# Taking both parts of an operand in one 512-column product, and adding the halves afterwards

**Trace summary.** The page is one execution under the profiler, slowest core; times in us unless marked ns, Lnnn a source line. Parts: engine busy times, 40 slices in busy tenths (PEclk is TensorE's granted clock), DMA queues, the critical chain, the costliest instruction groups (busy, mean ns, idle before and its releaser), DMA issues.

```text
span 1033.8 us, 18077 instructions
## 1 busy us (share of the span) xinstructions
PE 956.2 (92%) x7302; PEld 902.1 (87%) x7302; DVE 586.8 (57%) x1237; ACT 541.2 (52%) x920; POOL 655.6 (63%) x314
## 2 busy tenths in 40 slices
PE   4789999996989799999999978989999999999996
PEld 3789999985778589999999967878889999999996
DVE  5856667657877555666652158764434656666211
ACT  5346555554454457666655554344544676566432
POOL 6454354534445367888878764755656978888881
PEclk9889999988989989999999979999999999999998
DMA  9332323232232226555545934534425656555531
GB/s 287 118 123 83 122 83 123 82 111 74 68 116 82 81 97 214 188 198 170 187 160 178 209 83 122 156 90 122 124 82 174 213 168 202 183 192 166 184 113 41
DMA packets 169426, 143.88 MB, mean 139 GB/s; under 512 B 15232, under 2 KB 167040, under 8 KB 169344
## 3 DMA queue, kind: packets, MB, share of 16 engines
q1 hardware_dynamic: 167840, 140.41, 44.1%
q10 hardware_dynamic: 1504, 2.33, 0.7%
HBM read 141.68 MB, written 1.05 MB: 138 GB/s over the span
## 4 chain that ended last, share of the span: by engine, by line
PE 72%; DVE 16%; ACT 7%; issue 4%; DMA 0%; POOL 0%; ACTq 0%; DVEq 0%; SPq 0%
PE bank L1054 70%; DVE m_cv L1568 2%; ACT w_high L1307 2%; ACT L1307 1%; DVE sco L1568 1%; DVE H L1568 1%; DVE hg_qdec L1562 1%; DVE relu L1565 1%; DVE m_SEG L1565 1%; DVE hg_q L1568 1%; DVE XL L1568 1%; DVE m_Y L1568 1%; DVE hg_state L1568 0%; DVE m_pad L1562 0%; DVE m_MT L1568 0%
## 5 line engine op out<-in xcount | busy, mean ns | idle before, releaser
L2045 POOL TENSOR_TENSOR w_low<-w_raw,w_high 128x1024 fp32r<-128x1024 f32 (+3 forms) x270 | 631.1, 2361 | 302.8 <-ACT w_high L1307 302.6
L1054 PE MATMUL bank<-XH,w_high 128*128 128x256 f32 (+3 forms) x1480 | 444.2, 300 | 15.1 <-ACT XH L1307 9.3
L1054 PE MATMUL bank<-XH,w_low 128*128 128x256 f32 (+3 forms) x1480 | 426.8, 288 | 3.0 <-DVE w_low L1562 3.0
L1054 PE MATMUL bank<-XL,w_high 128*128 128x256 f32 (+3 forms) x1480 | 426.8, 288 | 1.0 <-DVE XL L1568 0.9
L1307 ACT ACTIVATE w_high<-w_raw 128x1024 fp32r<-128x1024 f32 (+4 forms) x274 | 266.5, 1014 | 97.0 <-PE bank L1054 95.2
L1054 PEld LDWEIGHTS bank<-XH,w_high 128*128 128x128 f32 (+1 forms) x1480 | 285.5, 193 | 29.4 <-ACT w_high L1307 9.3
L1054 PEld LDWEIGHTS bank<-XL,w_high 128*128 128x128 f32 (+1 forms) x1480 | 285.2, 193 | 3.9 <-DVE XL L1568 2.3
L1054 PEld LDWEIGHTS bank<-XH,w_low 128*128 128x128 f32 (+1 forms) x1480 | 285.3, 193 | 3.8 <-DVE w_low L1562 3.2
L1568 DVE SCALAR_TENSOR_TENSOR ff_cv<-bank,vec,ff_cv 128x256 f32<-128x256 f32 (+2 forms) x176 | 85.0, 483 | 42.2 <-ACT ff_cv L1307 38.9
L1054 PE MATMUL bank<-AH,w_high 128*128 128x256 f32 x352 | 100.0, 284 | 1.4 <-DVE bank L1562 1.4
L1054 PE MATMUL bank<-AH,w_low 128*128 128x256 f32 x352 | 99.6, 283 | 0.0
(11 more groups left out here) (268 smaller groups left out, 1359.1 us busy)
## 6 DMA issues: line engine op xcount, KB each, us to landing
w_raw<-in_w_in SPq DMA_DIRECT2D x26, 1024.0 KB, 5.2
w_raw<-in_ffn_w_up SPq DMA_DIRECT2D x22, 1024.0 KB, 5.1
w_raw<-in_w_up SPq DMA_DIRECT2D x22, 1024.0 KB, 5.0
w_raw<-in_w_in SPq DMA_DIRECT2D x39, 512.0 KB, 5.0
w_raw<-in_w_out SPq DMA_DIRECT2D x8, 1024.0 KB, 5.1
w_raw<-in_ffn_w_down SPq DMA_DIRECT2D x8, 1024.0 KB, 5.3
w_raw<-in_w_down SPq DMA_DIRECT2D x8, 1024.0 KB, 5.1
w_raw<-in_w_o SPq DMA_DIRECT2D x4, 1024.0 KB, 5.1
```

Of the source, the lines that this page charges most:

```text
L1054: return engine.matmul(o, lhsT, rhs, start=start, stop=stop, skip_group_check=True)
L2045: engine.tensor_tensor(w_low[n % NSPLIT][:, c], raw[n % NRAW][:, c], w_high[n % NSPLIT][:, c].bitcast(F), SUB).then_inc(S["low"])
```

**Timings so far.**

| | before |
|---|---|
| median of 3 runs | 1038.7 us |
| profiled execution | 1035.75 us, span 1033.8 us |
| PE busy | 956.2 us (92%) |
| DVE, ACT, POOL busy | 57%, 52%, 63% |
| chain that ended last | PE 72%, DVE 16%, ACT 7%, issue 4% |

**Computes.**

```python
# first block (16 meta tokens ahead of the sequence)
h = h + jnp.concatenate([out_a, out_b], axis=-1) @ w_out[l]
h = h + conv_glu_ffn(rmsnorm(h, norm2_w[l]), ...)        # its down-projection: down1
...
# second block
x = x + merged @ w_o[l]                                   # wo
h = rms_norm(x, g_ffn[l])
up = causal_dwconv_2(h @ w_up[l], conv_w_ffn[l])          # gate2, val2: 1024 -> 2 x 2816
gate, val = jnp.split(up, 2, axis=-1)
x = x + (jax.nn.silu(gate) * val) @ w_down[l]             # down2: 2816 -> 1024
```

**Modification.** For the down-projections, the output projection `wo` and the second up-projection, the two matmuls with `w_high` become one of 512 columns, whose right-hand operand is the rounded part and the remainder side by side. Its result takes the whole bank: the left half also gets the `w_low` product, the right half holds the product with the remainder. A reader has to add the halves. In the down- and output projections VectorE adds each half to the residual, one after the other. In the second up-projection ScalarE first copies the right half to SBUF, VectorE adds that copy to the left half, and then multiplies by `rstd` as before.

```diff
-        XH, XL = keep("XH", [P, KD, T1], R), keep("XL", [P, KD, T1], R)
+        XX = keep("XX", [P, KD, 2, T1], R)
+        XH, XL = XX[:, :, 0, :], XX[:, :, 1, :]
...
+        PAIRS = {"h": XX, "mg": MGX, **{"act%d.%d" % (g, k0): AA for g in (1, 2) for k0 in (0, 8, 16)}}
...
-                    mm(o, hi[:, k, c0:c0 + m], x1, begin, False)
-                    pe.wait_ge(*low_there)
-                    mm(o, hi[:, k, c0:c0 + m], x2, False, False)
+                    if s.x in PAIRS:
+                        pe.wait_ge(*low_there)
+                        mm(banks[b][0:m, :].rearrange("p (o t) -> p o t", o=2), hi[:, k, c0:c0 + m],
+                           PAIRS[s.x][:, k0 + k, :, 0:T2], begin, False)
+                    else:
+                        mm(o, hi[:, k, c0:c0 + m], x1, begin, False)
+                        pe.wait_ge(*low_there)
+                        mm(o, hi[:, k, c0:c0 + m], x2, False, False)
                     pe.wait_ge(*at("low" if n >= 2 else "low_first", "split", n, half))
                     ins = mm(o, lo[:, k, c0:c0 + m], x1, False, end)
...
+                        if g == 2:
+                            act.wait_ge(*tile_done(n, i))
+                            if u >= 2:
+                                old, m = ffn_nth[g, u - 2]
+                                act.wait_ge(*at("join", "read", *tile_of[old, m]))
+                            fn(frest[:, u % 2, :], banks[bank_of[n, i]][:, T2:2 * T2], ACT.Copy).then_inc(S["rest"])
                         act.wait_ge(*at("evict", *stage))
...
             elif kind[:-1] in ("gate", "val"):
+                if kind[-1] == "2":
+                    v.wait_ge(*at("rest", *stage))
+                    tt(bank, bank, frest[:, ffn_turn[kind, arg] % 2, :], ADD).then_inc(S["join"])
+                    v.wait_ge(*at("join", *stage))
                 tt(bank, bank, factor, MUL).then_inc(S["evict"])
             elif kind in ("down1", "down2", "wo"):
-                tt(H2[arg], bank, H2[arg], ADD).then_inc(S["evict"])
+                tt(H2[arg], bank, H2[arg], ADD).then_inc(S["join"])
+                v.wait_ge(*at("join", *stage))
+                tt(H2[arg], banks[bank_of[n, i]][0:m, T2:2 * T2], H2[arg], ADD).then_inc(S["evict"])
```

More of the change, by code:

```diff
@@ L653, in of @@
             what = slabs[at[0]].tiles[at[1]][0]
-            more = {"xbc": {"xcv": 1}, "u": {"u_v": 3, "u_a": 1}, "bg": {"bg_v": 1, "yc_h": 1, "yc_l": 1},
+            more = {"wo": {"join": 1}, "down1": {"join": 1}, "down2": {"join": 1}, "xbc": {"xcv": 1}, "u": {"u_v": 3, "u_a": 1}, "bg": {"bg_v": 1, "yc_h": 1, "yc_l": 1},
                     "gate": {"gate_a": 1}, "mg1": {"mg_v": 1}, "mg2": {"mg_v": 1, "mg_h": 1, "mg_l": 1}}
             if what[:-1] in ("gate", "val"):
-                return {"evict": 1, "f_cv": 1}
+                return {"evict": 1, "f_cv": 1, "rest": int(what[-1] == "2"), "join": int(what[-1] == "2")}
             return {"evict": 1, **more.get(what, {})}
@@ L801, in build_program @@
         cur = [phase]
-        AH, AL = place("AH", [P, MF, T2], R, cur), place("AL", [P, MF, T2], R, cur)
+        AA = place("AA", [P, MF, 2, T2], R, cur)
+        AH, AL = AA[:, :, 0, :], AA[:, :, 1, :]
         fcv = place("ff_cv", [P, 4, T2], F, cur)
+        frest = place("ff_rest", [P, 2, T2], F, cur)
         MEMR = place("MEMR", [P, KD, T2], F, cur)
@@ L843, in build_program @@
         MG = place("MG", [P, KD, T2], F, cur)
-        MGH, MGL = place("MGH", [P, KD, T2], R, cur), place("MGL", [P, KD, T2], R, cur)
+        MGX = place("MGX", [P, KD, 2, T2], R, cur)
+        MGH, MGL = MGX[:, :, 0, :], MGX[:, :, 1, :]
         assert cur[0] <= temps_end
```

**Predicted.** TensorE bounds the kernel before, the ScalarE-VectorE loop the second up-projection after: about 41 us lost, some 8 us hidden, about 3 us saved elsewhere, 1.5 us lost to second adds; net about +31, 1069 us, 8 in 10 between 1050 and 1084.

**Effect.** New time over old: 1.041, so slower.

The kernel became slower: 1079.9 us median (1079.07 to 1080.45, 4 runs) against 1038.5 us before, a ratio of 1.041, 95% interval [1.038, 1.045]. The kernel before took 1032.9, 1037.1 and 1037.7 us (medians) when it was run again beside the experiments, because its runs fall into two groups, near 1030 and near 1038 us, so each experiment is judged by its ratio to the kernel before as measured beside it. The page of the kernel after: its span, TensorE's busy time and the chain that ended last.

A forecast was written before the change was run, and what follows sets the result against it.

The forecast's parts named there:

- a loop of ScalarE and VectorE: Second up-projection: copy, add, multiply and tap in a row replace TensorE as the bound, costing about 41 us over 22 slabs.
- The size of the loop: Second up-projection: ScalarE's durations and waits per slab of two tiles add up to about 7.5 us, where TensorE needs 5.5.
- 8 us of lag hidden by the first slabs of the last down-projection: After the second up-projection: weights rounded ahead, six banks and first down-projection slabs, needing only early channels, hide some 8 us.
- The saving per product: All changed products: one matmul less saves at most about 11 ns, at most 8.4 us over the kernel for 768 pairs.
- The rival named beforehand: Second up-projection: copies and adds overlap with the rest, TensorE stays the bound, about 1032 us; chance of faster 0.10.

**Why the prediction was right, and which term was off.**

**The forecast: slower, because the stage changes its limit from TensorE to a loop of ScalarE and VectorE. Right, and shown.** In the second up-projection each tile's right half is copied by ScalarE, added by VectorE and multiplied by VectorE, and ScalarE, which takes its work in order, cannot write its tap of the convolution (a scaled copy of the tile) before that. It stands still for about 1.03 us in every tile. The loop takes 7.49 us per slab of two tiles, where TensorE took 5.65 us before. That loop is the main cause of the 41.4 us (1038.5 to 1079.9 us): with copy and add kept, but three 256-column products in that stage, the kernel took 1080.1 us, 1.045 times the kernel before as measured beside it; with the 512-column products kept, but no copy and add there, 1034.6 us, 1.000 times.

**It is the order and not the work.** The add alone, without the copy, took 1034.8 us (0.998 times the kernel before) although VectorE was 79% busy in the stage. The copy alone, with the multiply made to wait for it, took 1058.8 us (1.024). And with all the work kept, but ScalarE's tap moved one step later, the high part of the activation behind it, and the down-projection's first banks chosen by age, the kernel took 1034.7 us (0.998), with ScalarE 73% busy in the stage instead of 52%.

**The size of the loop: forecast 7.5 us per slab, measured 7.22 us (gates) and 7.75 us (values).** It came from adding up the durations of the old trace along the new order of the two engines. 22 slabs times 1.84 us over TensorE's 5.65 us make 40.5 us, and the stretch that holds the stage grew by 42.6 us. That the average fits to the hundredth is partly luck: the sum was 0.3 us too long for gates, and for values 0.25 us too short, because there ScalarE waits 1.60 us for VectorE's product, a wait that the sum did not have.

**The term that was off: 8 us of lag hidden by the first slabs of the last down-projection.** The forecast was 1069 us, and the kernel took 1079.9 us; without these 8 us the sum of the forecast comes to about 1078 us. Nothing was hidden in that start. The first product of the down-projection needed a bank that one of the last gates still held, and TensorE waited 8.13 us. With one idle bank and the longest free ones taken first, the stretch from the output projection to the last product became 7.4 us shorter in the trace. The kernel took 1073.8 us, though its ratio to the kernel before, 1.037 [1.032, 1.043], overlaps with 1.041 [1.038, 1.045]. So the work was there to hide the lag behind, as forecast, but the order of the banks locked it out; the forecast had weighed operand and weights at that point, and not who held the bank.

**The saving per product: "at most" 11 ns forecast, 4.5 ns measured in the second up-projection and 7 to 14 ns in the last down-projection.** 11 ns was what 117.6 ns leaves if a column costs one cycle at 2.4 GHz. In the second up-projection, with TensorE saturated, one product of 512 and one of 256 columns took 348.4 ns against 352.9 ns for three of 256, so the 512-column one took an estimated 348.4 - 117.6 = 230.8 ns, almost twice 117.6. In the last down-projection three of 256 took 358.0 ns, and the wide one with its companion 343.6 or 350.9 ns in two kernels with the same code there; why the pace differs stays open. So "at most" did not hold everywhere. In the kernel without copy and add 3.8 us were gained between the start of the output projection and the end of that down-projection, 2.3 us of them in the down-projection itself. That is one trace, and it is little against the 40 us that the saving had to pay for.

**The rival named beforehand, copies and adds that overlap and about 1032 us, needed another order.** In the order as changed it did not happen. In the reordered kernel TensorE did stay the bound, but the gain was smaller than that rival had it: 1034.7 us is 0.998 [0.995, 1.001] times the kernel before, where 1032 against 1038.7 us would be 0.994. With the last tile of each down- and output projection left in three products as well, it was 0.997 [0.995, 1.000].

**What to carry to other kernels.**

Before an operation is moved to engines that have 35% to spare, write down the chain from one copy to the next on the in-order engines with measured durations: two engines that had been 64% busy became the bound, at 52% and 59%, as soon as ScalarE had to wait for VectorE behind its own copy. The cure here was to put other work of the waiting engine (such as the rounding of weights) between the two ends of the hand-over, one or two steps of the schedule; no work had to be removed. And where a lag is to be hidden by the next stage, check that stage's first bank as well as its operands.

**What the hardware showed besides.**

When TensorE went on after standing for 8.13 us, its granted clock was 0.51 for 3.8 us, the lower of its two levels, 1.2 GHz. The windows of the kernel after, for the wait, what followed it and the stretch behind that, and below them a stretch in the middle of the second up-projection:

```profile
994.50:1002.70 8.20, 0.07 (x1) 0.00 (x0) 4.46 (x10) 4.12 (x9) 5.71 (x3) 0.81 0.41 128
1002.70:1006.50 3.80, 3.79 (x12) 3.24 (x13) 2.58 (x6) 2.62 (x6) 0.91 (x2) 0.51 0.60 204
1006.50:1010.00 3.50, 3.50 (x21) 3.05 (x20) 0.42 (x1) 0.35 (x1) 2.80 (x2) 1.00 0.01 3
...
883.60:887.00 3.40, 3.40 (x12) 2.91 (x11) 2.28 (x6) 2.78 (x5) 1.28 (x1) 0.50 0.94 300
```

12 products in 3.8 us against 21 in the next 3.5 us: the wait cost not only itself but about 1.7 us more (12 x 174 ns is 2.1 us, and they took 3.8 us). This agrees with the two states that the Trainium skill gives in "TensorE: Matmul & The Clock Gate", section "What's actually happening". At the lower level a product of 512 and one of 256 columns took 0.64 us together (1003.52 to 1004.16), against about 0.35 us at the higher: 1.8 times as long, not twice.

The clock also fell in the middle of the second up-projection, to 0.50 from 883.6 to 887.0 us, where TensorE had stood only for waits of the loop (2.54 us before the product at 882.55). There it cost the kernel little, because the loop set the pace: ScalarE's wait behind its copy stayed at 1.04 us, but for one of 1.41 us at 891.82.

Little of a product's time is fixed. In the second up-projection the time went from 117.6 to an estimated 230.8 ns (348.4 ns for one of 512 and one of 256, less 117.6) between 256 and 512 columns, so a column cost 0.442 ns and the rest some 4 to 5 ns. The Trainium skill's "TensorE: Matmul & The Clock Gate", in "Wait — 56ns, not 53.3ns?", gives one cycle of 2.4 GHz per column and about 2.5 ns besides; an estimate by it is 109 ns and 216 ns. The fixed part is small in both; the products took 7 to 8% longer here, and the measurement decides.
